# Attention's last twelve units: three gate projections run whole in every fourth unit instead of a quarter in each

## The diff under test

The helper that ran a quarter of a projection (`early_part`) goes, with the two arguments of `split_product` that it used. In the last twelve steps TensorE runs the whole projection with the ordinary `heavy` in the fourth step of every four, at the place where the last quarter stood. ScalarE and VectorE are as before: they evicted the bank in that same fourth step already. The count of matmuls, transposes, copies and transfers stays the same.

```diff
-            def split_product(out, terms, first=0, last=None):
-                last = len(terms) if last is None else last
-                for x, (a_hi, a_lo, b_hi, b_lo) in list(enumerate(terms))[first:last]:
+            def split_product(out, terms):
+                for x, (a_hi, a_lo, b_hi, b_lo) in enumerate(terms):
                     nc.tensor.matmul(out, a_hi, b_hi, start=(x == 0), stop=False)
                     nc.tensor.matmul(out, a_hi, b_lo, start=False, stop=False)
                     end = nc.tensor.matmul(out, a_lo, b_hi, start=False, stop=(x == len(terms) - 1))
                 return end
-
-            def early_part(n, x):
-
-                _, br, f, c = JOBS[n]
-                t = slice(CH[c][0], CH[c][0] + CH[c][1])
-                if x == 0:
-                    hv_wait_free(pe, BANK_BEFORE[n])
-                    pe.wait_ge(ring_split, LOAD_OF["pre", br, f] + 1)
-                w_hi, w_lo, _ = ring_of(LOAD_OF["pre", br, f])
-                end = split_product(HV[BANK[n]][:, 0:CH[c][1]],
-                                    [(w_hi[:, k, :], w_lo[:, k, :], h_hi[:, k, t], h_lo[:, k, t]) for k in range(KD)],
-                                    2 * x, 2 * x + 2)
-                if x == 3:
-                    end.then_inc(hv_full[BANK[n]], 1)
 
@@ attention_step(u), v = u - 2
                 if v >= 0:
                     if len(groups_A(v)) > 1:
                         weights_transposed(v, 1)
-                    if u in LATE:
-                        early_part(*part_A(u))
+                    if u in LATE and part_A(u)[1] == 3:
+                        heavy(part_A(u)[0])
                     values(v)
                 if u in A_TAIL:
                     tail_transposed(A_TAIL[u])
```

## The program it belongs to

```python
h = rmsnorm(x, norm_x)
proj = h @ w_in
(aq, ak, av, az, gq, gk, gv, gz, gr, mq, mz, gl) = jnp.split(proj, ...)
...
# branch A: differential attention, causal with ALiBi, query blocks of 128, 4 heads, 2 maps each
s = jnp.einsum('bqhcd,bkhcd->bhcqk', qi, kf) * scale
p = jax.nn.softmax(where(dist >= 0, s + bias, -inf), axis=-1)
a = p[:, :, 0] - lam * p[:, :, 1]
oa = jnp.einsum('bhqk,bkhd->bqhd', a, vf)
ua = (rmsnorm(oa, g_oa) * (1.0 - lam_init)).reshape(B, T, A_WIDTH) * silu(az) @ w_branch[0]
...
g_a, g_b, g_m = jnp.split(gl, 3, axis=-1)
merged = sigmoid(g_a) * ua + sigmoid(g_b) * ub + sigmoid(g_m) * um
y = x + merged @ w_o
```

## Baseline

| what | value |
|---|---|
| time, median of 3 runs | 1324.71 us (1321.75 to 1325.03) |
| the profiled execution | 1324.4 us, span 1322.6 us |
| TensorE matmul busy (PE) | 1271.2 us, 96% of the span |
| VectorE busy (DVE) | 555.0 us, 42% |
| ScalarE busy (ACT) | 453.9 us, 34% |
| GpSimd busy (POOL) | 129.1 us, 10% |
| mean granted TensorE clock | 0.987 of full |

### Its profile

One profiled execution on the slowest core, in us unless ns is written; L12 is line 12 of the kernel. 1 busy time (PEld: TensorE's weight loads), 2 busy tenths in 40 slices (PEclk: granted clock), 3 DMA queues, 4 the chain that ended last, 5 costly groups with the idle time before them and its releaser, 6 DMA issues.

```text
span 1322.6 us, 19409 instructions
## 1 busy us (share of the span) xinstructions
PE 1271.2 (96%) x7790; PEld 1108.1 (84%) x7790; DVE 555.0 (42%) x1213; ACT 453.9 (34%) x1023; POOL 129.1 (10%) x222
## 2 busy tenths in 40 slices
PE   6999999999997999999979999999999999999997
PEld 5788889888776886889967788778899999999886
DVE  5663435556872223257754344331223222223511
ACT  5553224545662243346552334221212111112200
POOL 0000000011031000000001000000012222322000
PEclk9999999999998999989979999999999999999999
DMA  7432111111007330101121230333111114210432
GB/s 254 154 119 88 41 48 44 33 33 32 7 12 213 107 100 33 32 17 45 47 97 40 89 103 10 111 120 115 49 48 40 34 49 141 70 49 12 151 101 71
DMA packets 91657, 97.79 MB, mean 74 GB/s; under 512 B 8690, under 2 KB 65970, under 8 KB 91442
## 3 DMA queue, kind: packets, MB, share of 16 engines
q1 hardware_dynamic: 85938, 81.00, 20.0%
q0 software_dynamic: 4336, 13.90, 2.9%
q10 hardware_dynamic: 1296, 1.67, 0.3%
HBM read 80.99 MB, written 15.56 MB: 73 GB/s over the span
## 4 chain that ended last, share of the span: by engine, by line
PE 88%; DVE 5%; DMA 3%; ACT 2%; issue 1%; SPq 0%; POOLq 0%; POOL 0%; DVEq 0%; ACTq 0%
PE heavy L957 14%; PE heavy L958 14%; PE heavy L959 14%; PE heavy L983 7%; PE heavy L985 7%; PE heavy L984 7%; PE heavy L1048 4%; PE scores L1101 3%; PE attended L1126 2%; PE scores L1270 1%; DMA arena<-x_prompt 1%; PE transposed L1115 1%; PE scores L1371 1%; PE transposed L1078 1%; DMA w_o_whole<-w_o 1%
## 5 line engine op out<-in xcount | busy, mean ns | idle before, releaser
L1540 ACT ACTIVATE arena<-heavy 128x364 f32<-128x364 f32 (+1 forms) x108 | 50.9, 471 | 357.6 <-PE heavy L959 354.1
L957 PE MATMUL heavy<-h_hi,rc_hi 128*128 128x364 f32 (+1 forms) x456 | 156.2, 343 | 0.0
L958 PE MATMUL heavy<-h_lo,rc_hi 128*128 128x364 f32 (+1 forms) x456 | 150.5, 330 | 0.0
L959 PE MATMUL heavy<-h_hi,rc_lo 128*128 128x364 f32 (+1 forms) x456 | 150.4, 330 | 0.0
L715 POOL TENSOR_TENSOR merged<-merged,arena 128x364 f32<-128x364 f32 (+1 forms) x48 | 65.3, 1360 | 404.1 <-DVE arena L2022 404.1
L957 PE MATMUL heavy<-h_hi,rp_hi 128*128 128x364 f32 (+1 forms) x312 | 102.6, 329 | 0.0
L958 PE MATMUL heavy<-h_lo,rp_hi 128*128 128x364 f32 (+1 forms) x312 | 102.4, 328 | 0.0
L959 PE MATMUL heavy<-h_hi,rp_lo 128*128 128x364 f32 (+1 forms) x312 | 102.4, 328 | 0.0
L2022 DVE SCALAR_TENSOR_TENSOR arena<-arena,heavy 128x364 f32<-128x364 f32 (+1 forms) x48 | 25.5, 531 | 179.4 <-PE heavy L959 179.4
L957 PEld LDWEIGHTS heavy<-h_hi,rc_hi 128*128 128x128 f32 x456 | 86.8, 190 | 4.9 <-issue 3.9
L958 PEld LDWEIGHTS heavy<-h_lo,rc_hi 128*128 128x128 f32 x456 | 86.6, 190 | 0.0
(11 more groups left out here) (346 smaller groups left out, 2840.3 us busy)
## 6 DMA issues: line engine op xcount, KB each, us to landing
rc_whole<-w_in SPq DMA_DIRECT2D x19, 512.0 KB, 4.0
out<-arena POOLq DMA_DIRECT2D x36, 256.0 KB, 3.3
rp_whole<-w_in SPq DMA_DIRECT2D x13, 512.0 KB, 3.8
arena<-x_prompt SPq DMA_DIRECT2D x8, 512.0 KB, 6.8
arena<-cache_k_a SPq DMA_DIRECT2D x16, 256.0 KB, 3.4
arena<-cache_v_a SPq DMA_DIRECT2D x16, 256.0 KB, 4.1
ra_whole<-w_in SPq DMA_DIRECT2D x8, 512.0 KB, 4.0
arena<-cache_mem_k SPq DMA_DIRECT2D x8, 512.0 KB, 5.2
```

What stands on the lines that cost most here:

```text
L957: nc.tensor.matmul(out, a_hi, b_hi, start=(x == 0), stop=False)
L958: nc.tensor.matmul(out, a_hi, b_lo, start=False, stop=False)
L959: end = nc.tensor.matmul(out, a_lo, b_hi, start=False, stop=(x == len(terms) - 1))
L1540: nc.scalar.activation(tanh[m % 2][:, 0:cw], bank[:, 0:cw], ACT.Tanh, scale=0.5)\
```

## On the chip

About level: a run takes 0.47% more time than it did.

The changed kernel takes 1330.23 us (median of 6 runs, 1329.81 to 1331.85) against 1324.78 us for the kernel before, timed beside it: a ratio of 1.0047, 95% interval 1.0034 to 1.0060. It is slower: by 5.5 us as the difference of the medians, by 6.2 us (4.5 to 7.9) by the ratio of the runs, which is the measure used for the experiments.

A forecast was written before the change was run, and what follows sets the result against it. TensorE was taken to bound the late attention units and what follows, with VectorE as second limit. 4.1 + 2.4 - 1.5 = +5.0 us gave 1329.7 us, range 1326.0 to 1333.5.

The forecast's parts named there:

- The wait for ScalarE's copies: Late attention units: without their six matmuls, the values' products wait about 0.45 us for ScalarE's copy; 4.1 us in nine.
- VectorE as second limit: Late units, mostly with a tail: shortening brings TensorE closer to VectorE; 0.8 us on each of three groups, 2.4 us.
- What the long step gives back: End of attention: VectorE catches up during the long unit, returning a 0.8 us wait and smaller ones, about 1.5 us.
- The strongest objection: Late units: next scores wait less on VectorE after long units, gaps shrink from 0.45 to 0.2 us; sum +1 us.
- The rival: Late attention: the long step starves VectorE of scores and attention falls behind; posed with the experiments, without a stated chance.

## Afterwards

### Why the change was slower, and the prediction right

The main cause: the quarter projections were filler for waits of TensorE, and the nine steps that lost theirs hardly became shorter. 9.0 us of matmuls were taken out of nine steps and put into three. A step's length is taken from its first scores to those of the next step. The nine became 1.8 us shorter together, the three 8.0 us longer; the difference, 6.3 us in the late steps, is the loss (1330.23 us measured against 1324.78, and 6.2 us by the ratio of the runs). Behind the late steps both kernels take 932.5 us. The three long steps grew by no more than the matmuls added to them, so the bunching by itself cost nothing.

- **The wait for ScalarE's copies.** The prediction: without a quarter the values wait about 0.45 us for the copy of the transposed weights, 4.1 us in nine steps. The trace after has nine such waits, 0.33 to 0.57 us each, 4.1 us in all. That the missing cover is what costs, and not the bunching, is shown: with every quarter kept in its step but moved behind the values, twelve such waits appeared (5.4 us), and the kernel took 6.1 us more than before (1330.24 us). With one of a projection's eight blocks (0.5 us) given back to each of the nine steps, those steps kept the lengths of empty ones to 0.01 us, and the kernel lost 2.4 us (1.2 to 3.4) instead of 6.2.
- **What the wait costs beyond its length: left out.** The prediction took the idle time between the listed end of the transposes and the values, 0.45 us, for the loss of a step. Its own times say more: it let the values start at 343.45 us instead of 343.83, only 0.4 us earlier for 1.0 us of matmuls removed, so that 0.6 us is lost. The six bare steps without a tail lost 0.57 to 0.85 us each, 4.25 us together, with recorded waits of 2.7 us. About 0.26 us more goes per wait. In the first late step, 0.12 us of it is a later start of the scores behind the values (1.32 us against 1.20); the first of the values' matmuls is listed at 0.38 us there and at 0.27 before, and why is not shown. The rest is room that the records hide: matmuls back to back start 0.167 us apart while each is listed as 0.33 us long, so an idle time counted from a listed end comes out about 0.16 us short.
- **VectorE as second limit: right in kind, mis-sized.** The prediction put 0.8 us of VectorE on each of three tail steps (those in which a tail is also scaled and transposed), beside the copies' 0.45. From each of them 1.0 us was taken out, and each lost all of it, to about 0.01 us: 5.16, 5.63 and 6.12 us before, 5.15, 5.63 and 6.11 after. So 3.0 us go to the tail steps, copies included, where the prediction's terms make 3.75. With the tail steps alone bare, they again lost the whole 1.0 us each, and the kernel took 2.8 us more (1.5 to 4.0). The path in the first of them runs from the scores through VectorE's two maps, the tail's scaling and the combination to the next transposes, 6.82 us before and 6.81 us without the quarter. In the other two it goes through the two maps and the tail's scaling to the tail's transposes. The quarter was on neither path. The trace before showed this already; the prediction had only the 0.17 us wait from it.
- **What the long step gives back: too large.** The prediction took 1.5 us for VectorE's lead at the end of attention. The last long step grew by 2.07 us, the other two by 3.00 and 2.97, so it gave back 0.9: the 0.8 us wait behind it is gone, and little else.
- **The sum.** In the late steps: 4.25 + 3.0 - 0.9, or 6.3 us with the unrounded lengths. Predicted: 4.1 + 2.4 - 1.5 = 5.0. The mechanism was right; the cost per wait was too small, and the two VectorE terms, each too large and of opposite sign, partly cancelled. That the total, 1329.7 us, came within 0.5 us of the measured median is in part luck: it owes something to this and to the spread of the runs. Against the 6.3 us of the late steps it is 1.3 us short.
- **The strongest objection**, gaps shrinking to 0.2 us because VectorE is further ahead after a long step: the waits in the steps right behind the first two long ones are 0.46 and 0.35 us, as long as those one step later. No lead of VectorE shortened them. The +1 us that the prediction gave for this case is also not its own sum: gaps of 0.2 us in nine steps, with the other two terms kept, make 1.8 + 2.4 - 1.5 = +2.7.
- **The rival**, VectorE starved by the long step: its longest wait for scores did rise from 1.2 to 3.6 us, but with no long step at all, every quarter kept and moved behind the values, its waits for scores were larger still (12.0 against 8.6 us in all), and the kernel lost as much. The steps right behind the long ones, where a late VectorE would show, became shorter (4.85 to 4.58 and 5.39 to 5.02 us). So the starved VectorE is not what makes the loss.

### What to carry to other kernels

An engine that is busy through a whole stage can still have slack hidden in the order of its work: small independent pieces placed between a producer and the consumer of another engine's answer cost little, and collecting them into one piece exposes every such wait again. Before moving filler, work out for each step how much of it stands in the shadow of a wait (transposes to copy to values here, 0.6 to 0.85 us), and follow the chain through the step: where it runs through another engine and past the filler, as in the tail steps here, taking the filler out returns nothing. Where a verdict by total time lies between two theories, the lengths of the single steps, from start to start of the same instruction, can decide it.

### What the runs showed of the hardware

The listed ends of matmuls hide short waits of TensorE. In the kernel with one block per step no idle time is listed on the matmuls before the values, yet in the first late step the values start 0.39 us after the last matmul's start, where 0.17 us is usual. The Trainium skill, page "Perfetto Trace Analysis", section "Tensor Engine Instruction (MATMUL, LD_WEIGHTS)", says that the start reported for a TensorE instruction is where it begins to fetch its data, and that the end is estimated from its size. The traces fit that, with matmuls listed at 0.33 us that start 0.167 us apart. The row of TensorE's weight loads does show the wait in that step:

```profile
329.70 1.19 PEld L1126 LDWEIGHTS attended<-arena 128*128 128x128 f32 x10 [0.37 <-ACT arena L1680]
```

Weight loads list six such waits in the late steps of that kernel, 1.6 us in all. So TensorE's short waits are read here from the starts of its matmuls, and the weight loads tell what released them.
